# Three transposes of a forward chunk, moved from TensorE to SBUF-to-SBUF DMA

## The chip, the cores and the metric

The kernel runs on all 8 cores of one Trainium2 chip. Each core computes one of the eight sequences on its own; the cores exchange nothing. The metric is the device time in microseconds of the slowest core. A core has five engines that run side by side and meet through semaphores: TensorE (PE, matmul), VectorE (DVE), ScalarE (ACT), GpSimd (POOL) and SyncE (SP). Here SP issues nearly all plain DMAs and POOL the casting and the indirect ones. All of them run on the same 16 DMA engines of the core.

## The reference

One layer of a bidirectional encoder, on x of shape (4096, 1024) per core:

```
h   = RMSNorm(x) * (1 + scale1) + shift1
P   = h @ W_in + b_in                        # columns: u|v, z, x|B|C, dt
y_a = RMSNorm(gelu(u) * (w_s[head] @ LayerNorm(gelu(v)) + b_s))      # per 128-row chunk
y_b = groupRMSNorm((SSD_fwd + SSD_bwd + D * xs) * silu(z))           # Mamba-2 scan, both directions
x1  = x + gate1 * (concat[y_a, y_b] @ W_out)
h2  = RMSNorm(x1) * (1 + scale2) + shift2
out = RMSNorm(x1 + gate2 * HierMoE(h2))      # router on h2: top group of 4, top 2 of 8 experts
```

Three tiles of each 128-row chunk have to be turned from rows-on-partitions to channels-on-partitions before a matmul can contract over the channels: y_a and y_b (each 128 x 1024) ahead of W_out, and h2 (128 x 1024) ahead of the router's weights.

## The kernel before

The program has three stages. First comes a backward pass over the chunks (lines 674 to 1019, to about 823 us): it projects x|B|C, convolves, does the backward scan and both directions' work inside a chunk, and stores y_d, xs, B and C to HBM. Then comes the forward pass over the 32 chunks of 128 rows (lines 1356 to 1374, about 860 to 2000 us): it loads those, adds the forward scan, computes gMLP, the output projection and the router. Last comes the expert stage (lines 1530 to 1589), which gathers rows per expert tile and combines them.

The loop of the forward pass, for chunk c, calls `hload(c + 2)`, `loads(c)`, `zpart(c)`, `gmlp(c)`, `ssd(c)`, then `outp(c - 1)`, and every fourth chunk `router`. `gmlp` ends in the tile ya, `ssd` in yb; each is transposed into one half of yT (two buffers), which is what the output projection in `outp` (L1255) contracts over. `outp` then makes h (named h2 in the program), stores it for the expert stage (L1266), transposes it into h2T and multiplies by the router's weights (L1274).

Before the change the transpose is `transp8` (L1146): eight 128x128 transposes on PE into one PSUM bank (recorded under L1152), followed by one copy out of PSUM: on DVE for ya (L1189) and yb (L1244), on ACT for h (L1269).

The order of work is not written by hand. Every operation is recorded with what it reads and writes and with an estimated duration. `_place` (L182) then runs a greedy plan: on each engine the next operation is the one that can start first, and among those that can start at once the one emitted first. A DMA occupies its issuing queue for its `dur`, then a shared transfer time of bytes / 270 KB per us, then 2.0 us (L256 to 262). The plan's order on each engine is fixed in the program; at run time each engine, and SP's queue too, goes through its list in that order and waits on semaphores. An operation late at run time holds up everything behind it on its engine.

The load of yv (L1069, the 512 KB of y_d for one chunk) has two buffers. The load of chunk c + 2 therefore waits for the last reader of the buffer in chunk c, the multiply that writes yb (L1240). Its first consumer is the add at L1233 on DVE. `wjob` (L985) issues casts of expert weights on POOL during the forward pass, a pair (L993, L995) at a time, and the router scatters the tokens' positions with small indirect DMAs (L1349).

Of the kernel before, what the change touches and what calls it, by code (L numbers as in the profile page):

```python
# [8 lines left out]
BF16 = mybir.dt.bfloat16  # L9
I32 = mybir.dt.int32  # L10
ALU = mybir.AluOpType
AF = mybir.ActivationFunctionType
# [450 lines left out]
def build_nc(S):  # L463
# [43 lines left out]
    out = nc.dram_tensor("out", [S, D], F32, kind="ExternalOutput").ap()  # L507
# [16 lines left out]
    op, dma = P.op, P.dma  # L524
# [621 lines left out]
    def transp8(src, skeys, dst, dkey, cls="S"):  # L1146
        v = P.ps(1, cls)

        def tr(e):
            pb = v.ap().bitcast(BF16)  # L1150
            for k in range(8):
                ins = e.transpose(out=pb[:, k * 128:(k + 1) * 128], in_=src[:, k * 128:(k + 1) * 128], identity=ident_bf)  # L1152
            return ins
        op("pe", tr, reads=skeys + [cbf], writes=[v], dur=tpe(1024, 8))
        return v

    def gmlp(c):
        s, u_, v_ = sm[c % 3], gu[c % 2], gv[c % 2]
        vu = tproj(c, 0)
        op("act", lambda e: e.activation(out=u_[:], in_=vu.ap(), func=AF.Gelu), writes=[vu, u_], dur=1.05, tab="gelu")  # L1160
        vv = tproj(c, 1)
        op("act", lambda e: e.activation(out=v_[:], in_=vv.ap(), func=AF.Gelu, accum_out=s[:, 0:1]), writes=[vv, v_, (s, 0)], dur=1.25, tab="gelu")
        op("act", lambda e: e.activation(out=junk[:], in_=v_[:], func=AF.Square, accum_out=s[:, 1:2]), reads=[v_], writes=[(s, 1), "junk"], dur=1.25)
        op("dve", lambda e: e.tensor_scalar(out=s[:, 2:3], in0=s[:, 0:1], scalar1=1.0 / D, scalar2=None, op0=ALU.mult),
           reads=[(s, 0)], writes=[(s, 2)], dur=0.16)
        op("dve", lambda e: e.tensor_tensor(out=s[:, 3:4], in0=s[:, 2:3], in1=s[:, 2:3], op=ALU.mult), reads=[(s, 2)], writes=[(s, 3)], dur=0.16)
        op("dve", lambda e: e.scalar_tensor_tensor(out=s[:, 4:5], in0=s[:, 1:2], scalar=1.0 / D, in1=s[:, 3:4], op0=ALU.mult, op1=ALU.subtract),
           reads=[(s, 1), (s, 3)], writes=[(s, 4)], dur=0.16)
        rpow(c, 4, 5, 1)
        op("dve", lambda e: e.scalar_tensor_tensor(out=s[:, 6:7], in0=s[:, 2:3], scalar=-1.0, in1=s[:, 5:6], op0=ALU.mult, op1=ALU.mult),  # L1170
           reads=[(s, 2), (s, 5)], writes=[(s, 6)], dur=0.16)
        op("dve", lambda e: e.tensor_scalar(out=v_[:], in0=v_[:], scalar1=s[:, 5:6], scalar2=s[:, 6:7], op0=ALU.mult, op1=ALU.add),
           reads=[v_, (s, 5), (s, 6)], writes=[v_], dur=0.54)
        op("dve", lambda e: e.tensor_tensor(out=v_[:], in0=v_[:], in1=lng_bc[:], op=ALU.mult), reads=[v_, lng_bc], writes=[v_], dur=0.69)
        pm = P.ps(2, "S")

        def mms(e):
            for hh in range(8):
                ins = e.matmul(pm.ap()[:, hh * 128:(hh + 1) * 128], lhsT=wsT_bf[:, hh, :], rhs=v_[:, hh * 128:(hh + 1) * 128], start=True, stop=True)
            return ins  # L1180
        op("pe", mms, reads=[wsT_bf, v_], writes=[pm], dur=tpe(1024, 8))
        op("dve", lambda e: e.tensor_tensor(out=gt[:], in0=pm.ap(), in1=CB[:].rearrange("p h d -> p (h d)"), op=ALU.add),
           reads=[CB], writes=[pm, gt], dur=1.22)
        op("dve", lambda e: e.tensor_tensor(out=gt[:], in0=gt[:], in1=u_[:], op=ALU.mult), reads=[gt, u_], writes=[gt], dur=1.22)
        op("act", lambda e: e.activation(out=junk[:], in_=gt[:], func=AF.Square, accum_out=s[:, 7:8]), reads=[gt], writes=[(s, 7), "junk"], dur=1.25)
        rpow(c, 7, 8, D)
        op("act", lambda e: e.activation(out=ya[:], in_=gt[:], func=AF.Copy, scale=s[:, 8:9]), reads=[gt, (s, 8)], writes=[ya], dur=1.15)
        vt = transp8(ya, [ya], None, None)
        op("dve", lambda e: e.tensor_copy(out=yT[c % 2][:, 0:8, :].rearrange("p k l -> p (k l)"), in_=vt.ap().bitcast(BF16)),  # L1189
           writes=[vt, (yT[c % 2], 0)], dur=0.69)  # L1190

    def zpart(c):
        vz = tproj(c, 2)
# [3 lines left out]
    def ssd(c):  # L1197
        s, y_, xs_, bc = sm[c % 3], yv[c % 2], xsc[c % 2], BCc[c % 2]
        z_ = zs[c % 2]
        yf = y_[:].rearrange("p h d -> p (h d)")  # L1200
        if c > 0:
            vo = P.ps(2, "S")
            cb = cyb[c % 2]

            def mmo(e):
                for g in range(2):
                    ins = e.matmul(vo.ap(g, 1), lhsT=bc[:, 1, g * 128:(g + 1) * 128], rhs=cb[:, g * 512:(g + 1) * 512], start=True, stop=True)
                return ins
            op("pe", mmo, reads=[(bc, 1), cb], writes=[vo], dur=tpe(1024, 2))
            op("dve", lambda e: e.tensor_tensor(out=ytm[:], in0=vo.ap().rearrange("p (h d) -> p h d", d=64), in1=bcl(E_F[:, c, :], [128, 16, 64]),  # L1210
                                                op=ALU.mult), reads=[(E_F, c // CPT)], writes=[vo, ytm], dur=1.22)
        if c < NCH - 1:
            op("dve", lambda e: e.tensor_tensor(out=xw2[:], in0=xs_[:], in1=bcl(W_F[:, c, :], [128, 16, 64]), op=ALU.mult), reads=[xs_, (W_F, c // CPT)],
               writes=[xw2], dur=1.22)
            vS = P.ps(2, "S")

            def mmS(e):
                for g in range(2):
                    ins = e.matmul(vS.ap(g, 1), lhsT=bc[:, 0, g * 128:(g + 1) * 128], rhs=xw2[:, g * 8:(g + 1) * 8, :].rearrange("p h d -> p (h d)"),
                                   start=True, stop=True)  # L1220
                return ins
            op("pe", mmS, reads=[(bc, 0), xw2], writes=[vS], dur=tpe(1024, 2))
            cf_ = cyf[:].rearrange("p h d -> p (h d)")
            if c == 0:
                op("dve", lambda e: e.tensor_copy(out=cf_, in_=vS.ap()), writes=[vS, cyf], dur=1.2)
            else:
                op("dve", lambda e: e.tensor_tensor(out=cyf[:], in0=cyf[:], in1=bcl(dec_F[:, c, :], [128, 16, 64]), op=ALU.mult), reads=[cyf, (dec_F, c // CPT)],
                   writes=[cyf], dur=1.22)
                op("dve", lambda e: e.tensor_tensor(out=cf_, in0=cf_, in1=vS.ap(), op=ALU.add), reads=[cyf], writes=[vS, cyf], dur=1.22)
            nb = cyb[(c + 1) % 2]  # L1230
            op("act", lambda e: e.activation(out=nb[:], in_=cf_, func=AF.Copy), reads=[cyf], writes=[nb], dur=1.05)
        if c > 0:
            op("dve", lambda e: e.tensor_tensor(out=y_[:], in0=y_[:], in1=ytm[:], op=ALU.add), reads=[y_, ytm], writes=[y_], dur=1.22)  # L1233
        op("dve", lambda e: e.tensor_tensor(out=yf, in0=yf, in1=z_[:], op=ALU.mult), reads=[y_, z_], writes=[y_], dur=1.22)
        for g in range(2):
            op("act", lambda e, g=g: e.activation(out=junk[:, 0:512], in_=yf[:, g * 512:(g + 1) * 512], func=AF.Square,
                                                  accum_out=s[:, 9 + g:10 + g]), reads=[y_], writes=[(s, 9), "junk"], dur=0.85)
        rpow(c, 9, 11, 512, 2)
        for g in range(2):
            op("dve", lambda e, g=g: e.tensor_scalar(out=yb[:, g * 512:(g + 1) * 512], in0=yf[:, g * 512:(g + 1) * 512],  # L1240
                                                     scalar1=s[:, 11 + g:12 + g], scalar2=None, op0=ALU.mult),
               reads=[y_, (s, 11)], writes=[(yb, g)], dur=0.45)
        vt = transp8(yb, [(yb, 0), (yb, 1)], None, None)
        op("dve", lambda e: e.tensor_copy(out=yT[c % 2][:, 8:16, :].rearrange("p k l -> p (k l)"), in_=vt.ap().bitcast(BF16)),  # L1244
           writes=[vt, (yT[c % 2], 1)], dur=0.69)

    def outp(c):
        s, x_ = sm[c % 3], xr[c % 3]
# [15 lines left out]
           reads=[x_, (s, 14), G2_bc], writes=[h_], dur=1.28)  # L1264
        op("dve", lambda e: e.tensor_tensor(out=h_[:], in0=h_[:], in1=sh2_bc[:], op=ALU.add), reads=[h_, sh2_bc], writes=[h_], dur=1.22)
        dma("sp", lambda e: e.dma_start(out=h2_d[c * 128:(c + 1) * 128, :], in_=h_[:]), ("h2st", c % 2), reads=[h_], writes=[("h2d", c)], nbytes=1 << 18)  # L1266
        vt = transp8(h_, [h_], None, None)
        t_ = h2T[c % 2]
        op("act", lambda e: e.activation(out=t_[:].rearrange("p k l -> p (k l)"), in_=vt.ap().bitcast(BF16), func=AF.Copy), writes=[vt, t_], dur=1.05)  # L1269
        vl = P.ps(1, "S")  # L1270

        def mml(e):
# [417 lines left out]
```

How the kernel before makes its waits and increments, by code:

```python
                def body(h, e=e, lst=order[e]):  # L373
                    for o in lst:
                        for sem, val in plan[id(o)]:
                            h.wait_ge(sem, val)
                        ins = o.fn(h)
                        if o.is_dma:
                            ins.then_inc(o.dsem, 16)
                        elif o.sig:
                            ins.then_inc(self.esem[e], 1)
                    ck = self.clock[e]
                    for e2 in ENGS:
                        if e2 != e and self.cnt[e2] > ck.get(("e", e2), 0):
                            h.wait_ge(self.esem[e2], self.cnt[e2])
                    for g, (sem, tot, lst) in self.dma_sems.items():
                        if tot > ck.get(("d", g), 0):
                            h.wait_ge(sem, tot)
```

## Time and profile before

| | |
|---|---|
| median of 3 runs | 2603.32 us (2598.89 to 2618.89) |
| profiled execution, slowest core (core 6) | its span is 2598.8 us; the lowest of the three timed runs is 2598.89 us, so hardly any time lies around a span |
| spans of the 8 cores | 2578.4 to 2598.8 us |
| PE / DVE / ACT / POOL busy, share of the span | 65% / 58% / 39% / 15% |
| DMA moved | 400.01 MB, mean 154 GB/s |
| chain that ended last | PE 37%, DMA 26%, issue 13%, DVE 13%, ACT 8% |
| largest DMA in that chain | yv<-y_s, 9% |

Busy shares are averages over three stages of different character, so a stage is read by itself. The chain that ended last is followed back from the last instruction, at each step to what released it. "Issue" is time in which an engine waited for nothing that the profile shows. Matmuls are pipelined and their ends modelled, so PE's busy time is not PE at its peak.

### The profile page before, as it was taken

To read this page: it belongs to the slowest core of one execution; us is meant where nothing else is said; L and a number is where in the kernel's file an instruction comes from. 1 tells how busy PE (TensorE), PEld (TensorE's weight loads), DVE (VectorE), ACT (ScalarE), POOL (GpSimd) and SP (SyncE) were. 2 spreads that over 40 slices of the span, in tenths; PEclk is the share of its full clock that TensorE was granted. 3 is DMA by queue.
4 is the path that set the end of the run, shared out by engine and by line. 5 is a ranking of instruction groups with operands and counts; after the bars stand their busy time and mean duration, and the time that the engine had idled before them with its cause. 6 is when DMAs were issued, how large, how long until landed. Compare 5 with 4: busy or idle time off the path is not lost.

```text
span 2598.8 us, 33363 instructions; the slowest of 8 cores (2578.4 to 2598.8 us)
## 1 busy us (share of the span) xinstructions
PE 1696.9 (65%) x9933; PEld 830.7 (32%) x10115; DVE 1494.4 (58%) x3108; ACT 1022.3 (39%) x1612; POOL 400.6 (15%) x433
## 2 busy tenths in 40 slices
PE   0587767888784787855784757677753477888400
PEld 0343333443342343422331323233331244444200
DVE  2456737774573587654674645567576244444597
ACT  4254544564462454433342423434341233333221
POOL 0000000000000000102010010101011444445462
PEclk9898888899997898878886878888876699999755
DMA  8447886355788644467448464573720668878598
GB/s 219 124 139 193 187 171 179 125 152 132 153 205 164 174 132 123 65 129 68 115 68 112 102 69 95 65 132 77 126 68 29 222 233 278 273 258 267 164 292 277
DMA packets 183073, 400.01 MB, mean 154 GB/s; under 512 B 75858, under 2 KB 88278, under 8 KB 173426
## 3 DMA queue, kind: packets, MB, share of 16 engines
q1 hardware_dynamic: 141650, 250.52, 31.6%
q0 software_dynamic: 41248, 147.36, 30.2%
q8 instruction: 85, 1.39, 0.2%
q14 instruction: 90, 0.74, 0.1%
HBM read 451.87 MB, written 166.77 MB: 238 GB/s over the span
## 4 chain that ended last, share of the span: by engine, by line
PE 37%; DMA 26%; issue 13%; DVE 13%; ACT 8%; SPq 1%; POOL 1%; DVEq 1%; another core or an unknown queue 0%; ACTq 0%; POOLq 0%
DMA yv<-y_s 9%; PE PS L1133 8%; PE PS L1255 7%; PE PS L1492 5%; PE PS L724 4%; DMA y_s<-yt 3%; PE PS L831 3%; DMA wt<-wc_s,IDXW 2%; PE PS L1518 2%; PE PS L1152 2%; DMA xin<-x 2%; PE PS L882 1%; PE PS L883 1%; DMA wo_s<-wob 1%; DMA convw_t<-convw 1%
## 5 line engine op out<-in xcount | busy, mean ns | idle before, releaser
L1133 PE MATMUL PS<-wz,hTc 128*128 128x512 bf16 x1505 | 397.2, 409 | 59.4 <-ACT gu L1160 43.5
L1255 PE MATMUL PS<-wout,yT 128*128 128x512 bf16 x1004 | 264.8, 427 | 147.8 <-DVE rtn L449 135.2
L1133 PEld LDWEIGHTS PS<-wz,hTc 128*128 128x128 bf16 x1536 | 155.6, 104 | 264.1 <-issue 120.3
L1255 PEld LDWEIGHTS PS<-wout,yT 128*128 128x128 bf16 x1024 | 107.9, 107 | 303.2 <-issue 212.9
L1492 PE MATMUL PS<-wt,hsT 128*128 128x512 bf16 x732 | 183.4, 392 | 21.3 <-DMA wt<-wc_s,IDXW 18.5
L1269 ACT ACTIVATE h2T<-PS 128x1024 bf16<-128x1024 bf16 x32 | 32.7, 1023 | 361.0 <-PE PS L1152 361.0
L724 PE MATMUL PS<-hT,winx 128*128 128x512 bf16 x751 | 168.1, 380 | 9.6 <-ACT pre L727 7.9
L1349 POOL DMA_INDIRECT tok_s<-c2t,idx_all x64 | 72.2, 1127 | 546.9 <-DVE lgt L1278 307.5
L1522 DVE TENSOR_TENSOR yst<-PS,gate_bc 128x1024 bf16<-128x1024 f32 x95 | 116.1, 1224 | 51.3 <-PE PS L1518 31.2
L1233 DVE TENSOR_TENSOR yv<-yv,ytm 128x1024 f32<-128x1024 f32 x31 | 37.9, 1223 | 182.9 <-DMA yv<-y_s 182.9
L993 POOL DMA_DIRECT2D wc_s<-w13p x32 | 17.0, 531 | 804.1 <-DVE lgt L1278 203.4
L1484 ACT ACTIVATE hsT<-PS 128x1024 bf16<-128x1024 bf16 x95 | 96.9, 1021 | 95.8 <-PE PS L1152 91.4
L831 PE MATMUL PS<-pre,dgall 128*128 128x512 bf16 x468 | 115.6, 404 | 20.7 <-DVE pre L732 12.4
L882 PE MATMUL PS<-RR,gT 128*128 128x512 bf16 x231 | 95.9, 415 | 45.8 <-ACT Eb L885 14.5
L1495 ACT ACTIVATE s<-PS 128x256 bf16<-128x256 f32 x95 | 36.3, 383 | 210.8 <-PE PS L1492 165.6
L883 PE MATMUL PS<-cbf_t 128*128 128x512 bf16 x256 | 107.3, 419 | 14.0 <-DVE hT L705 11.2
L1518 PE MATMUL PS<-wt,aT 128*128 128x512 bf16 x370 | 96.5, 383 | 30.2 <-DVE aT L1508 25.7
L1474 POOL DMA_INDIRECT wt<-wc_s,IDXW x95 | 95.0, 1000 | 128.5 <-PE PS L1152 50.8
L727 ACT ACTIVATE pre<-PS,bxbc_t 128x512 bf16<-128x512 f32 x96 | 65.9, 687 | 115.7 <-PE PS L724 115.4
L1477 POOL DMA_INDIRECT hst<-h_s,IDXT x95 | 95.7, 1008 | 86.6 <-PE PS L1152 62.3
L1496 DVE TENSOR_TENSOR at<-PS,s 128x256 bf16<-128x256 f32 x95 | 40.2, 424 | 117.7 <-ACT s L1495 97.8
L724 PEld LDWEIGHTS PS<-hT,winx 128*128 128x128 bf16 x768 | 74.6, 98 | 101.8 <-issue 14.8
(299 smaller groups left out, 3455.0 us busy)
## 6 DMA issues: line engine op xcount, KB each, us to landing
wc_s<-w13p POOLq DMA_DIRECT2D x32, 1024.0 KB, 13.8
ys_s<-yst SPq DMA_DIRECT2D x95, 256.0 KB
xin<-x SPq DMA_DIRECT2D x32, 512.0 KB, 5.5
xin<-w_ada SPq DMA_DIRECT2D x32, 512.0 KB, 7.3
y_s<-yt SPq DMA_DIRECT2D x32, 512.0 KB
wc_s<-w2p POOLq DMA_DIRECT2D x32, 512.0 KB, 18.6
xr<-x SPq DMA_DIRECT2D x32, 512.0 KB
yv<-y_s SPq DMA_DIRECT2D x32, 512.0 KB, 9.4
```

The lines of the kernel that those rows point to most:

```text
L724: ins = e.matmul(v.ap(), lhsT=winx[:, k, j * 128:(j + 1) * 128], rhs=hT[:, k, :], start=(k == 0), stop=(k == 7))
L831: ins = e.matmul(v.ap(), lhsT=dgall[:, j, kk, :], rhs=pre[:, j, kk:kk + TL], start=(kk == 0), stop=(kk == 4))
L882: e.matmul(vr.ap(), lhsT=gt_[:, c4 * 2 + d, :], rhs=rr[:, d, q * 512:(q + 1) * 512], start=True, stop=False)
L883: return e.matmul(vr.ap(), lhsT=ident_bf, rhs=mk, start=False, stop=True)
L1133: e.matmul(v.ap(n, 1), lhsT=hT_[:, k, :], rhs=wz[:, k, c0:c0 + 512], start=(k == 0), stop=False)
L1255: ins = e.matmul(vo.ap(n, 1), lhsT=yt_[:, kc, :], rhs=wout3[:, kc, n * 512:(n + 1) * 512], start=(kc == 0), stop=(kc == 15))
L1474: dma("pool", lambda e: e.indirect_dma_start(out=wt[i % NSTR][:], out_offset=None, in_=wc_d[:, :], in_offset=IOA(ap=IDXW[:, t:t + 1], axis=0),
L1477: dma("pool", lambda e: e.indirect_dma_start(out=hst[i % NH][:], out_offset=None, in_=h2_d[:, :], in_offset=IOA(ap=IDXT[:, t:t + 1], axis= ...
L1484: op("act", lambda e: e.activation(out=o_[:].rearrange("p k l -> p (k l)"), in_=v.ap().bitcast(BF16), func=AF.Copy), writes=[v, o_], dur=1.05)
L1492: ins = e.matmul(v.ap(), lhsT=h_[:, k, :], rhs=w_[:, k * 512:(k + 1) * 512], start=(k == 0), stop=(k == 7))
L1518: ins = e.matmul(v.ap(n, 1), lhsT=a_[:, k, :], rhs=w_[:, 4096 + k * 1024 + n * 512:4096 + k * 1024 + (n + 1) * 512], start=(k == 0), stop= ...
L1522: op("dve", lambda e: e.tensor_tensor(out=y_[:], in0=v.ap(), in1=gate2_bc[:], op=ALU.mult), reads=[gate2_bc], writes=[v, y_], dur=1.22)
```

## The change

Each of the three transposes becomes one DMA from SBUF to SBUF with the transpose flag, issued on SP. It reads the 128 x 1024 bf16 tile and writes the 128 x 8 x 128 tile, 256 KB. The PE transposes and the copies out of PSUM go, and with them the PSUM bank that each took. In the plan the new operation is a DMA with `dur` 0.5 and 2^18 bytes. The function `transp8` remains for the expert stage.

```diff
+    def xpose(dst, dkey, src, skeys, group):
+        dma("sp", lambda e: e.dma_start(out=dst, in_=src[:], transpose=True), group, reads=skeys, writes=[dkey], nbytes=1 << 18, dur=0.5)
+
     def gmlp(c):
...
-        vt = transp8(ya, [ya], None, None)
-        op("dve", lambda e: e.tensor_copy(out=yT[c % 2][:, 0:8, :].rearrange("p k l -> p (k l)"), in_=vt.ap().bitcast(BF16)),
-           writes=[vt, (yT[c % 2], 0)], dur=0.69)
+        xpose(yT[c % 2][:, 0:8, :], (yT[c % 2], 0), ya, [ya], ("yTa", c % 2))
...
-        vt = transp8(yb, [(yb, 0), (yb, 1)], None, None)
-        op("dve", lambda e: e.tensor_copy(out=yT[c % 2][:, 8:16, :].rearrange("p k l -> p (k l)"), in_=vt.ap().bitcast(BF16)),
-           writes=[vt, (yT[c % 2], 1)], dur=0.69)
+        xpose(yT[c % 2][:, 8:16, :], (yT[c % 2], 1), yb, [(yb, 0), (yb, 1)], ("yTb", c % 2))
...
-        vt = transp8(h_, [h_], None, None)
         t_ = h2T[c % 2]
-        op("act", lambda e: e.activation(out=t_[:].rearrange("p k l -> p (k l)"), in_=vt.ap().bitcast(BF16), func=AF.Copy), writes=[vt, t_], dur=1.05)
+        xpose(t_[:], t_, h_, [h_], ("h2T", c % 2))
```

## Rows read from the trace of the kernel before

**Rows 1.** The page, part 1: engine, busy us (share of the span), instructions.

```profile
PE 1696.9 (65%) x9933; PEld 830.7 (32%) x10115; DVE 1494.4 (58%) x3108; ACT 1022.3 (39%) x1612; POOL 400.6 (15%) x433
```

**Rows 2.** Windows: the three stages; busy us by engine, granted clock, DMA share, GB/s.

```profile
0.00:823.00 823.00, 569.96 (x3676) 285.00 (x3742) 473.65 (x764) 398.32 (x711) 37.34 (x76) 0.91 0.67 165
860.00:2000.00 1140.00, 781.09 (x4120) 364.61 (x4195) 704.26 (x1862) 448.36 (x637) 90.36 (x100) 0.82 0.51 96
2000.00:2600.00 600.00, 323.16 (x2056) 170.05 (x2094) 313.29 (x475) 167.66 (x255) 272.86 (x257) 0.81 0.74 245
```

**Rows 3.** Waits, 860 to 2000 us, DVE, PE, SP: us in total, times, longest.

```profile
DVE yv L1233 <- DMA yv<-y_s: 182.9, 15, 34.2
...
PE PS L1255 <- DVE rtn L449: 135.2, 8, 32.2
...
SPq L376 <- DVE yb L1240: 114.1, 26, 31.5
```

**Rows 4.** Groups of instructions by line: what is removed.

```profile
L1269 ACT ACTIVATE h2T<-PS 128x1024 bf16<-128x1024 bf16 x32 | 32.7, 1023 | 361.0 <-PE PS L1152 361.0
...
L1152 PE MATMUL PS<-cbf_t,ya 128*128 128x128 bf16 x256 | 23.4, 245 | 39.2 <-ACT ya L1187 18.3 <-DVE rtn L451 11.1 <-ACT junk L1260 5.0
...
L1189 DVE COPY yT<-PS 128x1024 bf16<-128x1024 bf16 x32 | 22.1, 689 | 16.6 <-PE PS L1152 15.7 <-issue 0.9
L1244 DVE COPY yT<-PS 128x1024 bf16<-128x1024 bf16 x32 | 21.9, 685 | 7.8 <-PE PS L1152 7.2 <-issue 0.6
...
L1152 PE MATMUL PS<-cbf_t,yb 128*128 128x128 bf16 x256 | 21.5, 233 | 26.0 <-DVE ytm L1210 17.7 <-DVE rtn L449 3.9 <-DVE sm L1167 2.4
L1152 PE MATMUL PS<-cbf_t,h 128*128 128x128 bf16 x256 | 21.3, 231 | 12.0 <-DVE rt L1309 6.0 <-DVE rtn L449 3.8 <-DVE runc L1340 1.5
```

**Rows 5.** Line L1069, the yv load: issue ns min/median/max, and its landing.

```profile
L1069 SPq DMA_DIRECT2D yv<-y_s x32: 319/320/1062, 822.6 to 1912.6; - x32
...
DMA to landing us min/median/max: 3.4/9.4/39.2
```

**Rows 6.** Timeline of DVE and SP at one chunk: start us, us, instruction.

```profile
1418.37 0.88 DVE L1240 TENSOR_SCALAR yb<-yv,sm 128x512 bf16<-128x512 f32 x2
...
1423.96 1.22 DVE L1233 TENSOR_TENSOR yv<-yv,ytm 128x1024 f32<-128x1024 f32 x1
...
1419.31 0.32 SPq L1069 DMA_DIRECT2D yv<-y_s  x1
```

**Rows 7.** Timeline of DVE and PE after a long stall, and its window.

```profile
1394.31 1.23 DVE L1233 TENSOR_TENSOR yv<-yv,ytm 128x1024 f32<-128x1024 f32 x1 [34.17 <-DMA yv<-y_s]
...
1396.29 9.45 PE L1255 MATMUL PS<-wout,yT 128*128 128x512 bf16 x31 [32.21 <-DVE rtn L449]
...
1355.00:1395.00 40.00, 9.02 (x53) 4.42 (x52) 3.20 (x7) 4.61 (x6) 1.28 (x3) 0.65 0.96 56
```

**Rows 8.** Line L711 (hT_s store): issue ns; line L866 (C_s store): landing.

```profile
L711 SPq DMA_DIRECT2D hT_s<-hT x32: 519/734/6148, 96.2 to 692.5; - x32
...
DMA to landing us min/median/max: 6.6/17.3/28.0
```

**Rows 9.** DMA queues: two rows of 860:2000 us, one of 100:800.

```profile
q1 hardware_dynamic: 36076, 78.12, 24.5%
...
wc_s<-w2p POOLq DMA_DIRECT2D x19, 512.0 KB, 20.1
...
q1 hardware_dynamic: 70972, 85.76, 39.9%
```

**Rows 10.** Timeline of DVE and PE at the last chunk.

```profile
1965.25 0.88 DVE L1240 TENSOR_SCALAR yb<-yv,sm 128x512 bf16<-128x512 f32 x2
...
1967.39 0.69 DVE L1244 COPY yT<-PS 128x1024 bf16<-128x1024 bf16 x1 [0.61 <-PE PS L1152]
...
1966.28 1.01 PE L1152 MATMUL PS<-cbf_t,yb 128*128 128x128 bf16 x8 [2.00 <-DVE rtn L435]
1968.61 8.12 PE L1255 MATMUL PS<-wout,yT 128*128 128x512 bf16 x31 [1.32 <-DVE sm L456]
```

## The prediction

> **What bounds the kernel now.** I read the stages first, then the forward pass alone: who waits there, what the removed work costs, and what the DMA queues are doing.
>
> The engine totals hide the answer: DVE is busy for 58% of the span [rows 1], but by stage this is a kernel of three parts [rows 2]. The change touches only the middle one, the forward pass from 860 to 2000 us, with 32 chunks in 1140 us, 35.6 us each. There no engine is near full: PE is busy 781 us, DVE 704, ACT 448. What stands out among the waits is one DMA: the add at L1233 waited 182.9 us for yv, 15 times in 31 chunks [rows 3]. Without that time DVE is busy for 704 / (1140 - 183) = 74%. So DVE's own chain is the second bound, and the arrival of yv the first.
>
> Why yv is late can be seen at one chunk. The load goes out on SP the moment yb is written, because yb's multiply is the last reader of the buffer, and its consumer on DVE comes only 4.65 us later in the written order [rows 6]. The least landing time of these loads is 3.4 us, the median 9.4, the worst 39.2 [rows 5]. SP waited 114.1 us for that same multiply [rows 3]. In the worst case DVE stood still for 34.2 us, and PE behind it for 32.2 us [rows 7]; in that stretch the DMA engines were busy for 0.96 of the time and moved only 56 GB/s. The cast of expert weights (19 jobs in this stretch, the second DMA of each landing after 20.1 us) runs through the whole stretch [rows 9]. The pass is therefore sensitive to what is put in front of yv on SP and on the DMA engines. That is where this change puts work.
>
> **The change part by part.**
>
> Removed, per chunk: 24 PE transposes, two DVE copies, one ACT copy. DVE loses 22.1 + 21.9 = 44.0 us, and the waits for PE ahead of these copies, 15.7 + 7.2 = 22.9 us [rows 4]; together 66.9. ACT loses 32.7 us; it is 39% busy, so I count nothing: DVE's work covers it, and without that cover it would be worth the 32.7. PE loses 66.2 us of modelled time in three groups [rows 4]; PE is not what the chunk waits for once yv is excluded, so again nothing, at most part of 66.2. Of DVE's 66.9 I take its busy share outside the yv waits: 66.9 x 0.74 = **-49 us**. Ends: 0 and -67.
>
> Added: three SP issues per chunk, 96 in all, and the time from issue to landing. No transposing DMA is in this trace, so its price is bounded.
> - Issue on SP: 0.32 us for a plain tile [rows 5], 0.73 us median for the hT_s store, which like the transpose moves 256 KB in 1024 pieces of 128 bf16 [rows 8]; the worst of those was 6.1. I take 0.73, the row with the same pieces.
> - Time on the 16 DMA engines: the low end is a plain tile of 128 packets at the forward pass's mean, 0.245 x 1140 x 16 / 36076 = 0.124 us a packet, so 0.99 us. The high end is 1024 pieces at the mean of the stage before, where pieces are small: 0.399 x 700 x 16 / 70972 = 0.063 us, so 4.0 us [rows 9]. I take the middle, 2.5.
> - Landing: 3.4 us (the least yv load) to 17.3 (median of C_s, 256-byte pieces in a busy stretch); I take 6.6, the least of C_s [rows 5, 8]. The old way from yb to the output projection took 1966.1 to 1968.6, 2.5 us [rows 10]. The plan that writes the order counts 0.5 + 0.97 + 2.0 = 3.5 us for the new DMA, so consumers are placed as if it landed then.
>
> Where it goes:
> 1. *In front of yv.* The transpose of yb and the yv load become ready on the same event, and the plan gives a tie to the operation emitted first, the transpose. The load starts 0.73 us later, with 2.5 us of transfer ahead of it: 3.2 us. In the 15 chunks that already wait this counts in full, 15 x 3.2 = 48. In the others there is 4.65 - 3.4 = 1.2 us of slack where the consumer is placed close, which I take to be half: 8 x 2.0 = 16. Together **+64 us**. Ends: 15 x (0.32 + 0.99) = 20, and 15 x 4.7 + 8 x 3.5 = 99. The transpose of ya waits on SP too; behind it are the next chunk's loads, which nothing waits for in this trace but yv. That of h sits beside the h_s store, which waits for the same tile: only its issue counts, 0.73 us of SP, covered by SP's own 114 us of waiting.
> 2. *PE in front of outp and of the logits.* PE runs in order, so a transpose later than the planned 3.5 us stops it. The weight jobs fill 19 x 20.1 = 382 us, a third of the stretch, so 11 chunks. There I expect the 9.4 us of yv's median, 5.9 us late; half of it falls in the yv wait of the same moment. 11 x 3 = **+33 us**; 0 if these land as planned.
> 3. *The last chunk,* where nothing overlaps: yb and h in series, 0.73 + 6.6 - 2.5 = 4.8 us each, **+10 us** (ends +2 and +31).
>
> Sum: -49 + 64 + 33 + 10 = +58 us. The profiled execution took 2598.8 us, 4.5 under the median of 2603.3, so 2657 there and **2661** for the median; I say 2660.
>
> One rule speaks against the change. The row: eight transposes and their copy take 1.0 and 0.69 us at the last chunk [rows 10]. The Trainium skill ("VectorE: DVE Perf Modes", The three transpose paths) has 390 ns for a 128x128 transpose on TensorE and 1309 ns by the DMA crossbar, and advises TensorE where a PSUM destination will do. By it, an estimate: eight blocks in a row take 10.5 us where I took 6.6, the sum is 8 us higher at the last chunk alone, and the choked rival below is likelier. The skill also speaks the other way ("Advanced Engine Details and Errata", X-Bar Transpose): transposing DMAs as fast as regular ones, at 350 to 400 GB/s. By it a tile takes an estimated 0.7 us, item 1 is 15 x 1.4 + 8 x 0.2 = 23, the sum +17, and the first rival is likelier. No row here decides between the two.
>
> **The rivals.**
>
> *Faster: it lands in time.* If issue and transfer are at their low ends (0.32 and 0.99 us) and landing is near 3.4, item 2 is 0, item 1 is +20 and item 3 +2, against -67: 2603 - 45 = 2558. There is more to gain: in the long stalls the copy that releases outp sits on DVE behind L1233, and PE waits with it [rows 7]. A transpose that lands before the stall lets PE do its 9.45 us meanwhile; 8 such stalls [rows 3] give up to another 76, down to 2482. It decides if a transpose lands within the planned 3.5 us. For it: the least yv load does so with twice the bytes. Against it: the 9.4 us median.
>
> *Much slower: the transposes choke the queue.* If each lands like C_s, at 17.3, outp waits 17.3 - 3.5 = 13.8 us in each of 32 chunks, 442 us with the gain gone: 3045. If at 12, 8.5 x 32 = 272, less the 183 of yv waits that overlap: about 2690. The middle is 2860. For it: 1024 small pieces per tile, three tiles a chunk, 96 x 4.0 = 384 us of all 16 engines on top of the 0.51 x 1140 = 581 they are busy now. It decides when a landing passes some 10 us. A transfer that falls apart into single elements would be far worse still; I give that 1 in 100, inside this case.
>
> *No change:* the gain on DVE and the delay of yv cancel, 2603, within 26 us.
>
> **How the numbers follow.** Forecast 0.40; faster 0.25; choked 0.15; no change 0.20. One per cent, 26 us, is about what can be told from no change. Forecast and choked are slower: 0.55. The forecast's own range is 2630 to 2720. The range of 8 in 10 reaches into both rivals: 2545 leaves out the deepest third of the faster case (0.08), 2860 the upper half of the choked one (0.08).
>
> **What would show it.** In the profile after: L1152 with ya, yb and h gone, L1189, L1244 and L1269 gone; DVE down by 44 us in the forward pass, ACT by 33. Item 1: the yv load issued a microsecond or more behind yb's multiply, with the transpose before it, and L1233 waiting in more than 15 chunks. Item 2: PE waiting in front of L1255 and L1274 for a DMA into yT and h2T. DMA share of the stretch: 0.51 plus 96 x 2.5 / 1140 = 0.72. I am wrong if L1233's wait does not grow, or if the transposes land in some 3 us; wrong in size if SP's issue of one takes several microseconds.

## The result, and the profile after

The changed kernel took 2500.14 us (median; 2495.72 to 2510.2), the kernel before 2608.74 us beside it: ratio 0.9577, 95% interval 0.9537 to 0.9618, so 4.2% or some 110 us faster. The prediction said 2660. Timed once more at the end, beside the kernel before: 0.9628 (0.9576 to 0.9681). In some executions the cores of one half of the chip show a lower granted clock and take longer (one of the kernel before: 2777 us, clock 0.74 there and 0.85 on the other half); the ratios here leave these out.

The stages of the changed kernel (columns as in [rows 2]; the forward pass now ends about 1900 us):

```profile
860.00:1900.00 1040.00, 735.22 (x3458) 321.05 (x3458) 649.01 (x1739) 424.75 (x607) 81.49 (x94) 0.84 0.75 132
1900.00:2497.00 597.00, 326.28 (x2113) 169.73 (x2113) 323.42 (x542) 168.44 (x258) 275.73 (x263) 0.81 0.73 247
```

The expert stage kept its length (600 and 597 us, [rows 2]); the forward pass lost the time. Its DMA share rose from 0.51 to 0.75; 0.72 was predicted. That is 0.75 x 1040 - 0.51 x 1140 = 199 us of the DMA engines for 96 tiles, 2.1 us each, where I had taken 2.5. It is an estimate: it takes all other transfers to last as long as before.

The waits of the changed kernel, 860 to 1900 us, on DVE, PE and SP (columns as in [rows 3]):

```profile
DVE yv L1234 <- DMA yv<-y_s: 151.9, 18, 36.5
DVE xr L1257 <- PE PS L1254: 73.2, 20, 9.3
...
PE PS L1254 <- DMA yT<-yb: 164.4, 16, 34.8
...
PE PS L1272 <- DMA h2T<-h: 30.6, 5, 21.2
...
SPq L376 <- DVE xr L1257: 240.4, 30, 17.7
SPq L376 <- ACT ya L1190: 177.9, 27, 32.6
```

Both stops that item 2 announced are there: PE waits for yT and for h2T to land. The stops for yv did not grow: 182.9 us in 15 before [rows 3], 151.9 in 18 now. PE's 135.2 us in front of the output projection for DVE [rows 3] are gone; the wait for the DMA stands in their place.

The new DMA: issue on SP, ns min/median/max, by tile, and the landing of all three in us:

```profile
L1158 SPq DMA_TRANSPOSE yT<-ya x32: 1216/1231/13135, 886.3 to 1876.7; - x32
L1158 SPq DMA_TRANSPOSE yT<-yb x32: 1215/1317/15238, 908.1 to 1878.5; - x32
L1158 SPq DMA_TRANSPOSE h2T<-h x32: 1323/1577/18036, 930.0 to 1899.6; - x32
...
DMA to landing us min/median/max: 3.1/6.8/45.7
```

The median landing is 6.8 us (over the 76 of 96 whose landing the profile shows); 6.6 was taken. The issue was taken too low: 0.73 us, and the medians are 1.2 to 1.6, the longest 18 in a stretch in which the DMA engines are full. One such stretch is the next (window, columns as in [rows 2], where the DMA share counts a transfer whole where it starts and so can pass 1; then DVE, SP and PE, as start, us, instruction):

```profile
1213.00:1250.00 37.00, 2.37 (x6) 0.87 (x7) 1.43 (x2) 2.23 (x2) 0.00 (x0) 0.57 1.18 91
...
1199.71 13.13 SPq L1158 DMA_TRANSPOSE yT<-ya  x1
...
1201.23 0.88 DVE L1241 TENSOR_SCALAR yb<-yv,sm 128x512 bf16<-128x512 f32 x2
...
1219.32 2.91 SPq L1158 DMA_TRANSPOSE yT<-yb  x1
1222.28 5.54 SPq L1069 DMA_DIRECT2D yv<-y_s  x1
...
1228.35 18.04 SPq L1158 DMA_TRANSPOSE h2T<-h  x1
...
1247.63 9.30 PE L1254 MATMUL PS<-wout,yT 128*128 128x512 bf16 x32 [34.79 <-DMA yT<-yb]
1248.57 1.23 DVE L1234 TENSOR_TENSOR yv<-yv,ytm 128x1024 f32<-128x1024 f32 x1 [36.52 <-DMA yv<-y_s]
```

PE is busy for 2.4 of these 37 us and DVE for 1.4; a stretch of the kernel before has 9.0 and 3.2 of 40 [rows 7]. The transpose of ya holds SP for 13 us from 1199.71, so that of yb leaves 17.2 us and the yv load 20.2 us behind yb's multiply. The output projection stands until yT lands, the add until yv does.

What sits in front of yv's load, at another chunk of the changed kernel (yb's multiply on DVE, then SP):

```profile
1320.37 0.88 DVE L1241 TENSOR_SCALAR yb<-yv,sm 128x512 bf16<-128x512 f32 x2
...
1321.93 1.22 SPq L1158 DMA_TRANSPOSE yT<-yb  x1
1323.20 0.56 SPq L1069 DMA_DIRECT2D yv<-y_s  x1
```

So the transpose does go first, as item 1 said, and the load leaves 1.95 us behind the multiply's end (0.06 in [rows 6]). That chunk is a mild one: over 30 chunks on all eight cores the load leaves 5.2 us behind in the mean and 2.6 in the median, where the kernel before has 0.16 and 0.07.

One core is a small sample: in the changed kernel the first to the last yb take 934 to 970 us by core. The table therefore gives means over the eight cores, from the first yb to the last, in us. DVE's stops are split by what they wait for; the last column is the rest: DVE at work, and the short gaps between instructions that are no stops. Kernels of one group stand together. Between groups one and the same kernel differs (the changed kernel: 945.0 and 980.2), so small differences between groups say nothing.

```
kernel                         yb to yb   DVE stops: yv     PE    ACT    DVE's own
before                          1055.6            160.6  120.1   49.8      715.2
changed                          945.0            153.0   88.0   42.5      653.3
b3 (before, plan hardly moved)  1084.1            187.1  123.4   49.2      715.0
b1 (before, another plan)        973.5            192.6   25.9   41.3      701.3
f3 (before, order kept, less)   1043.3            184.6  107.7   52.6      687.6
f4 (changed, order kept, more)   989.7            155.7   93.0   43.6      688.2
g1 (changed, yv planned later)   993.0              0.0  304.7   30.9      647.9
g2 (before, yv planned later)    967.9             85.1  112.1   40.9      710.5
e8 (changed, yv load first)      996.6            143.8  141.0   36.7      664.0
changed, at the end              980.2            180.7   98.8   38.5      653.6
```

From before to changed: 110.6 us shorter, of which DVE's own time 61.9, PE 32.1, yv 7.6, ACT 7.3. That is where the time went by bookkeeping; the experiments ask what caused it.

### The profile page after: what moved, and what is told of

It reads as the page before. It is cut to its first block, busy times and chain, and to the rows that moved or that the text cites. A ratio compares the mean times of both kernels' runs of the same rounds, so it can differ in the third digit from the quotient of the medians.

```text
span 2497.3 us, 31937 instructions; the slowest of 8 cores (2450.8 to 2497.3 us)
## 1 busy us (share of the span) xinstructions
PE 1646.4 (66%) x9347; PEld 776.9 (31%) x9347; DVE 1445.5 (58%) x3044; ACT 994.6 (40%) x1578; POOL 393.8 (16%) x433
## 4 chain that ended last, share of the span: by engine, by line
PE 36%; DMA 30%; issue 11%; DVE 11%; ACT 8%; SPq 3%; DVEq 0%; POOL 0%; ACTq 0%; POOLq 0%
PE PS L1254 8%; PE PS L1490 6%; DMA yT<-yb 5%; PE PS L1133 5%; DMA h2T<-h 4%; DMA wt<-wc_s,IDXW 3%; PE PS L831 3%; DMA y_s<-yt 3%; PE PS L1516 3%; PE PS L724 3%; DMA wo_s<-wob 2%; DMA out<-xc 2%; PE PS L882 1%; DMA x_s<-xr 1%; DMA xin<-x 1%
## 5 line engine op out<-in xcount | busy, mean ns | idle before, releaser
L1133 PE MATMUL PS<-wz,hTc 128*128 128x512 bf16 x1536 | 409.2, 415 | 59.4 <-ACT gu L1163 42.3
L1188 ACT ACTIVATE junk<-gt 128x1024 bf16<-128x1024 f32 x32 | 33.8, 1057 | 374.5 <-DVE gt L1187 278.5
L882 PE MATMUL PS<-RR,gT 128*128 128x512 bf16 x256 | 106.2, 415 | 57.9 <-DVE hT L705 21.6
L1234 DVE TENSOR_TENSOR yv<-yv,ytm 128x1024 f32<-128x1024 f32 x31 | 37.9, 1222 | 152.0 <-DMA yv<-y_s 151.9
```

Source lines behind the costliest of these rows:

```text
L882: e.matmul(vr.ap(), lhsT=gt_[:, c4 * 2 + d, :], rhs=rr[:, d, q * 512:(q + 1) * 512], start=True, stop=False)
L1133: e.matmul(v.ap(n, 1), lhsT=hT_[:, k, :], rhs=wz[:, k, c0:c0 + 512], start=(k == 0), stop=False)
```

## The experiments

The theories. *Work*: the time removed from DVE, PE and ACT is the gain. *Meeting*: PE stood 39.2 + 26.0 + 12.0 = 77 us in front of the transposes [rows 4], in a fixed order, and no longer meets them. *Order*: the plan places every operation anew after any edit, and the new order happens to be better. The experiments ran in five groups; the kernel before ran beside each (medians 2646, 2650, 2626, 2661 and 2656 us).

**One or two tiles at a time** (e1 to e4). Edit, here for e1: yb and h go back to the old path.

```diff
-        xpose(yT[c % 2][:, 8:16, :], (yT[c % 2], 1), yb, [(yb, 0), (yb, 1)], ("yTb", c % 2))
+        vt = transp8(yb, [(yb, 0), (yb, 1)], None, None)
+        op("dve", lambda e: e.tensor_copy(out=yT[c % 2][:, 8:16, :]..., in_=...), dur=0.69)
...
```

> Only ya is transposed by DMA; yb and h stay on TensorE. Meeting theory (the gain comes from PE no longer stopping, in its fixed order, in front of the transposes until their source is there): before, PE stood idle for 39 us ahead of ya's transposes, 26 ahead of yb's, 12 ahead of h's, half of all for ya; so about half of the 108 us, 2545 to 2565. Work theory (the gain is the removed busy time): DVE loses 22 of 44 us of copies, so about 2555 as well, with DVE busy down by 22. Order theory (the plan just happens to be better): no relation to the share, anything between 2500 and 2620.

> Only yb is transposed by DMA. Meeting theory: a third of the idle time is yb's (26 of 77 us), but the output projection now waits on PE for this DMA (164 us in the changed kernel), so little is left: 2560 to 2610. Work theory: 22 of 44 us of DVE copies, 2555. Order theory: no relation to the share.

> Only h is transposed by DMA; the copy that goes is ACT's. Meeting theory: 12 of 77 us of PE's idle time, 2585 to 2600. Work theory: DVE loses nothing, ACT 33 us at 39% busy, so 2600 to 2610. Order theory: no relation.

> ya and h by DMA, yb on TensorE with its DVE copy. If the wait of the output projection for the DMA of yb costs what it shows (164 us, of which most lies beside the yv wait), this beats the changed kernel: 2470 to 2500. If that wait only covers time in which DVE waits for yv anyway, it is slower than the changed kernel by yb's share, 2520 to 2550. Order theory: no relation.

Measured: ya alone 0.9556 (0.9475 to 0.9636), yb alone 0.9631 (0.9548 to 0.9714), h alone 0.9497 (0.9418 to 0.9575), ya and h 0.9881 (0.9822 to 0.994). Each alone gives about what all three give together, and the two that gain 4.4 and 5.0% alone give 1.2% together. h takes nothing from DVE and gains most. No sum of shares has this form: work and meeting fall as sole causes.

**The order alone** (b1, b4, b3, b2): every instruction of the kernel before, no transposing DMA. In b1 what reads a copy of a transposed tile counts as ready 2.6 us later in the plan, in b2 4.2 us later; in b4 that holds for h alone; in b3 the plan takes the two DVE copies for 0.75 us instead of 0.69.

```diff
-                x.ready = max(x.ready, o.t1 + lag)
+                x.ready = max(x.ready, o.t1 + lag + o.hold)
...
+        o.hold = 2.6
```

> The kernel before with all its instructions (TensorE transposes and copies, no transposing DMA); only the list scheduler's estimate changes: what reads a copy of a transposed tile counts as ready 2.6 us after the copy's planned end, about the 3.5 us that the changed kernel's plan allows from tile to landing. So every engine gets an order near that of the changed kernel while no work is removed. Order theory (the gain is the new order of the engines, above all that outp and logits matmuls are placed later behind their tiles): 0.95 to 0.98 of the kernel before, 2480 to 2560 us for a before of 2600 to 2646. Meeting theory (TensorE's stops in front of the transposes themselves cost the time): the transposes still stand in TensorE's order, so 0.99 to 1.02. Work theory (DVE's and ACT's removed copies): 1.0, since no copy is removed.

> The kernel before with all its instructions; only what reads the copy of h's transposed tile (the router's logits matmul) counts in the plan as ready 2.6 us after the copy's end. It is the order-only twin of the kernel with h alone transposed by DMA (0.950). Order theory: 0.94 to 0.98. Meeting theory: TensorE still stops in front of the transposes of h, ya and yb, 0.99 to 1.01. Work theory: 1.0.

> The kernel before with all its instructions; only the list scheduler's estimate of the two copies on VectorE changes from 0.69 to 0.75 us, which moves about 170 matmul groups of 2592 in TensorE's order and means nothing for any wait by design. It measures how far the time scatters with the order alone. Order theory in its plain form (any edit of the plan gives a time drawn from a spread of several per cent): away from 1.0 by 1 to 4 per cent, either sign. Meeting and work theories: 1.0 within 1 per cent.

> The kernel before with all its instructions and the copies' readers planned 4.2 us behind the copies' end (2.6 gave 0.962, 0 is the kernel before). Distance theory: more distance does no harm and may help a little, 0.945 to 0.97. Luck theory (2.6 happened to give a good order): anywhere between 0.96 and 1.02.

Measured: b1 2538.81 us, 0.9616 (0.9522 to 0.971); b4 0.9792 (0.9719 to 0.9865); b3 1.0015 (0.9955 to 1.0074); b2 0.9834 (0.9725 to 0.9942). So the order alone, with all the work kept, can give as much as the whole change. A nudge (b3) gave nothing, and more distance (b2) less than some (b1): distance in itself is not what counts.

b1 against b3, which takes as long as the kernel before, in the same group. Waits of b3, 912 to 1991 us, DVE and PE:

```profile
DVE yv L1233 <- DMA yv<-y_s: 205.5, 14, 36.6
DVE lgt L1278 <- PE PS L1274: 33.1, 8, 5.9
DVE xr L1258 <- PE PS L1255: 32.2, 15, 4.8
...
PE PS L1255 <- DVE sm L1167: 147.1, 8, 34.4
```

and of b1, 908 to 1889 us:

```profile
DVE yv L1234 <- DMA yv<-y_s: 202.8, 17, 41.1
...
DVE xr L1260 <- PE PS L1257: 20.3, 13, 4.3
...
PE PS L1179 <- DVE gv L1174: 139.0, 8, 37.7
```

The stops for yv are the same. What changed is the work that is left when one ends: in b3 eight stops of PE, 147.1 us, end at the output projection (L1255), in b1 eight, 139.0 us, at the small mixing matmul (L1179). The rows show why. One stop in b3 (DVE, PE):

```profile
1284.88 1.23 DVE L1233 TENSOR_TENSOR yv<-yv,ytm 128x1024 f32<-128x1024 f32 x1 [36.64 <-DMA yv<-y_s]
1286.02 0.68 DVE L1244 COPY yT<-PS 128x1024 bf16<-128x1024 bf16 x1
...
1286.85 8.51 PE L1255 MATMUL PS<-wout,yT 128*128 128x512 bf16 x32 [34.42 <-DVE sm L1167]
```

and a chunk of b1, one in which nothing stops for yv (DVE):

```profile
1293.81 0.88 DVE L1241 TENSOR_SCALAR yb<-yv,sm 128x512 bf16<-128x512 f32 x2
...
1295.55 0.69 DVE L1245 COPY yT<-PS 128x1024 bf16<-128x1024 bf16 x1
...
1303.81 1.22 DVE L1234 TENSOR_TENSOR yv<-yv,ytm 128x1024 f32<-128x1024 f32 x1
```

The copy that completes yT (L1244, in b1 L1245) and the add that waits for yv stand on the same engine. In b3 the copy comes behind the add, so 8.5 us of matmul are still to do when the stop ends; in b1 it comes 8 us ahead. By the table DVE's stops for PE fall from 123.4 to 25.9, which is 97.5 of the 110.6 us by which b1 is shorter than b3.

Counted over the profiled core of every kernel whose yb is still copied by DVE, this one feature nearly sorts the orders (the kernels ran in different groups, and in f3, e4, e1 and e3 work is gone too):

```
kernel    ratio    copy ahead of the add   stops for yv over 5 us with the copy behind
before    1             7 of 30                 10 of 10
b3        1.0015        5 of 30                 11 of 11
f3        0.9856        7 of 30                 11 of 11   (order of before, work cut)
e4        0.9881       19 of 30                  2 of 6
b2        0.9834       23 of 30                  3 of 10
b4        0.9792       21 of 30                  6 of 12
g2        0.9700       24 of 30                  2 of 6
b1        0.9616       25 of 30                  2 of 11
e1        0.9556       30 of 30                  0 of 10
e3        0.9497       30 of 30                  0 of 7
```

Why h alone by DMA gains most, though it takes nothing from DVE, is then no riddle: its plan has the copy first in all 30 places. No run changed this place alone, so it is a strong mark of the good orders and not a proof.

**Other plans for the changed kernel** (e6, e7): the same instructions, the transposing DMA priced at 1.4 us from issue to landing, as the old path was, or at the measured 6.7, in place of 3.5.

```diff
-                    o.t1 = dma_free + 2.0
+                    o.t1 = dma_free + (2.0 if o.tail is None else o.tail)
...
+        o.tail = 1.0   # e6: nbytes=27000, dur=0.3;  e7: tail 2.9, nbytes=675000, dur=1.3
```

> The changed kernel with all its instructions; only the list scheduler's price of a transposing DMA changes: 0.3 us of SP, 0.1 of transfer and 1.0 behind it, 1.4 us in all, which is what the old path of transpose and copy counted for, in place of 3.5. Distance theory (the gain is that readers of the transposed tile stand further behind it in every engine's fixed order, as in the kernel before with its copies planned 2.6 us later, 0.962): with the distance gone and landings of 6.8 us all of the gain is lost, 1.00 to 1.06 of the kernel before. Work theory (copies and transposes gone from DVE, ACT and PE): the work stays removed, 0.95 to 0.98.

> The changed kernel with all its instructions; the plan's price of a transposing DMA is what the trace of the changed kernel shows: 1.3 us of SP, 2.5 of transfer, 2.9 behind it, 6.7 us from issue to landing in place of 3.5. Distance theory: outp and logits matmuls stand further behind and TensorE's waits for landing tiles (164.4 and 34.1 us in the changed kernel) shrink: 0.93 to 0.955 of the kernel before. Work theory: no change against the changed kernel, 0.955 to 0.965.

Measured: e6 0.9601 (0.9515 to 0.9688), e7 0.9781 (0.9713 to 0.9849). The wrong price does as well as the plan's, the true one worse. The distance theory that I had formed from b1 falls in both.

**The work alone, at a fixed order** (f3, f4 and its repetition). f3: the plan and every engine's order of the kernel before; from the third chunk on a transpose and its copy move 1 of 8 blocks. The other blocks keep an earlier chunk's values, so tokens go to other experts than in the reference; from the last yb to the end it took 628 us in the mean of the cores, before 629. f4: every engine's order of the changed kernel; DVE gets 39 us back.

```diff
# f3
+        nk = 8 if c < 2 else 1
+        vt = transp8(ya, [ya], None, None, nk=nk)
...
# f4
+        def twice(e):
+            e.tensor_tensor(out=dumT[:], in0=pm.ap(), in1=CB[:]..., op=ALU.add)
+            return e.tensor_tensor(out=gt[:], in0=pm.ap(), in1=CB[:]..., op=ALU.add)
+        op("dve", twice, reads=[CB], writes=[pm, gt], dur=1.22)
```

> The kernel before with its own plan and exactly its order on every engine; from the third chunk on each of the three transposes moves 1 of its 8 blocks and each copy 128 of its 1024 columns (the other columns keep the values of an earlier chunk, so the routing is not the reference's; read the forward pass, not the expert stage). So the work of transposes and copies goes nearly away while no order, no wait and no DMA changes. Work theory at fixed order (the removed time of DVE, ACT and PE is what the change gains): 60 to 100 us shorter from first to last yb than the kernel before (1072 us). Order theory: at most 25 us shorter. Mixed: in between.

> The changed kernel with exactly its order on every engine; the add of PSUM and CB (L1185, 1.22 us) runs twice in each chunk, the first time into a tile that nobody reads, so VectorE gets back 39 us of the 44.0 that the change took from it. Work theory: 30 to 45 us slower than the changed kernel. Order theory: under 15 us slower, VectorE has idle time beside the stops for yv.

> The changed kernel itself, once more, beside its twin with VectorE's time given back. Expected: 0.950 to 0.965 of the kernel before.

> The kernel of f4 again (order of the changed kernel, VectorE's add L1185 twice, +39 us of VectorE), now on the same chip and beside the changed kernel. Work theory (in the changed kernel's order VectorE's time is on the path nearly one for one): 30 to 45 us slower than the changed kernel, 0.967 to 0.977 of before. Order theory (VectorE has room, its time is not the path in this order either): under 15 us slower.

Measured: f3 0.9856 (0.9799 to 0.9913), that is 38 us less (23 to 53). The first to the last yb took 1043.3 us, where before and b3, from other groups, have 1055.6 and 1084.1. f4 took 2575.29 and 2557.97 us, with no interval. In its repetition it took 0.9735 (0.9676 to 0.9794) and the changed kernel beside it 0.9628 (0.9576 to 0.9681): 0.0107 x 2656 = 28 us for 39 us of DVE, with some 21 to either side. At that rate DVE's whole 61.9 us would be worth 44, an estimate. So the work counts in both orders, with some 40 of the 110 us; the theory of work alone had 60 to 100 for f3. And in the changed kernel's order 0.0265 x 2656 = 70 us of the gain (55 to 86) are there with 39 of the copies' 44.0 us given back.

**The work back as dead weight** (e5): the changed kernel, with PE transposes and copies of a tile that is ready, their results unused.

```diff
+        dummy(c, "dve", om)        # transp8 of hTc, copy to dumT
         xpose(yT[c % 2][:, 8:16, :], (yT[c % 2], 1), yb, [(yb, 0), (yb, 1)], ("yTb", c % 2))
...
```

> The changed kernel with the removed work put back as dead weight: per chunk three groups of 8 TensorE transposes of a tile that is already there, two copies on VectorE of 0.69 planned us and one on ScalarE of 1.05, each through a PSUM bank of the same class, results unused; the DMA transposes stay. Nothing waits for a late tile any more, but the work of the kernel before is done. Work theory: all of the gain is lost, 0.99 to 1.01 of the kernel before. Meeting theory: most of the gain stays, 0.96 to 0.98. Order theory: no relation, anywhere from 0.94 to 1.0, since the plan is another once more.

Measured: one execution that can be compared, 2574.63 us beside a median of 2632.09 of the kernel before, 0.978, no interval. By it about half of the gain went. The added operations made another plan, so it does not part work from order.

**The place of yv** (e8, g1, g2). e8 emits the yv load ahead of yb's transpose, which undoes item 1. In g1 (changed) and g2 (before) the plan lets yv land 10 us later, so the add moves back.

```diff
# e8
+        if c + 2 < NCH:
+            yload(c + 2)
         xpose(yT[c % 2][:, 8:16, :], (yT[c % 2], 1), yb, [(yb, 0), (yb, 1)], ("yTb", c % 2))
...
# g1, g2
+        o.tail = 12.0     # on the yv load; 2.0 otherwise
```

> The changed kernel with the yv load of chunk c+2 put ahead of yb's transpose in the program (item 1 of the prediction: the transpose holds SP for 1.3 us and takes DMA time ahead of that load). Prediction's price of item 1, 3.2 us a chunk where the load is late: 18 stopped chunks of about 8.4 us, so 20 to 60 us faster than the changed kernel, 0.935 to 0.95 of the kernel before. Rival: the load lands late because of the weight casts' transfers and not because of 1.3 us of SP: 0.955 to 0.965, with the sum of DVE's waits for yv within 20 us of 151.9.

> The changed kernel with all its instructions; only the plan's landing time of the yv load goes from 2.0 to 12.0 us behind the transfer. In the trace of before and after the add at L1233 of chunk c+2 stands right behind yb of chunk c, whose end starts its load: it is placed as if the load landed in under 4 us, although its result is not needed until one chunk later. Theory A (yv's stops come from this placement): the add moves some 8 us back, the sum of DVE's stops for yv falls from 151.9 to under 110, and the time is 0.92 to 0.945 of before. Rival (the stops come from the choked DMA engines whatever the place of the add, or PE's order behind it turns worse): within 0.955 to 0.985.

> The kernel before with all its instructions and the same longer planned landing of yv (12.0 in place of 2.0 us behind the transfer). Theory A: DVE's stops for yv fall from 182.9 to under 130, 0.95 to 0.98 of before. Rival: 0.99 to 1.01.

Measured: e8 0.9796 (0.9688 to 0.9903), with 143.8 us of stops for yv, where the changed kernel has 153.0 and 180.7. Putting the load first neither shortens the stops clearly nor the time, which rather grew: both ranges expected were lower. The load now leaves 2.8 us behind the multiply in the mean of the cores, 5.2 in the changed kernel, but the plan gave every engine another order as well, so e8 does not measure item 1 alone. g1 0.9721 (0.9548 to 0.9895): the stops for yv are gone to the last one, and nothing is gained. g2 0.97 (0.9411 to 0.9989), the stops halved.

Where g1's stops went (waits 924 to 1948 us on DVE and PE; then one stretch on SP and PE, and its window):

```profile
DVE xr L1258 <- PE PS L1255: 285.0, 21, 47.4
...
PE PS L1255 <- DMA yT<-yb: 159.7, 9, 39.5
...
1235.65 20.38 SPq L1159 DMA_TRANSPOSE yT<-ya  x1
1256.12 11.32 SPq L1159 DMA_TRANSPOSE yT<-yb  x1
...
1284.01 8.66 PE L1255 MATMUL PS<-wout,yT 128*128 128x512 bf16 x32 [39.48 <-DMA yT<-yb]
...
1244.00:1284.00 40.00, 0.53 (x3) 0.06 (x2) 1.31 (x3) 2.31 (x2) 0.00 (x0) 0.57 1.23 49
```

The same 40 us stand still; now PE waits for yT, held by two transposes that keep SP for 31.7 us. It begins with a weight cast and the router's eight scatters on POOL, at 1226.76 and 1231.58 to 1242.07. The stop belongs to that stretch, not to yv; with the transposes on the DMA engines there are two tiles that can be caught in it. What in the stretch is slow, the cast or the scatters, was not tried.

## Why the prediction was wrong

**The change's prices** were near: landing 6.8 us for 6.6, DMA share 0.75 for 0.72, 2.1 us of the DMA engines for 2.5. Only SP's issue was off, 1.2 to 1.6 for 0.73. Neither estimate from the Trainium skill was met: the 10.5 us worked out from "VectorE: DVE Perf Modes" (The three transpose paths) is above the median landing of 6.8, the 0.7 us of transfer worked out from "Advanced Engine Details and Errata" (X-Bar Transpose) a third of the 2.1 estimated above.

**DVE, -49:** the sign was right and the size about so. At a fixed order 39 us of DVE are worth 28 us (f4), and nearly all the work, PE's and ACT's too, 38 (f3). DVE's own time fell by 61.9, more than the copies' 44.0.

**Item 1, +64: this step failed.** "In the 15 chunks that already wait this counts in full." The load does go out later, by more than the 3.2 us taken (5.2 in the mean of the cores), and more chunks wait (18 for 15), yet the stops did not grow (160.6 to 153.0 over eight cores). The prediction had named that as its sign of being wrong. It held two things fixed that moved. The first is the landing: from issue to landing the yv load took 10.8 us in the mean before and 7.6 after, over the 120 and 75 of 240 loads whose landing the profiles show. In the long stop above the load leaves 20.2 us late and lands 26.2 us after that, and the add waits 36.5; the load behind the stop in [rows 7] left at once, landed after 39.2 and cost 34.2. The second is the place of the add, the 4.65 us of slack: the new order puts 8.6 us of DVE's work between the multiply and the add, the old one 4.8 (means of the cores). That a long stop ends with the choked stretch, and not a fixed time behind the load's issue, fits these rows and g1; no run moved the load alone at a fixed order, so the two shares are not parted.

**Item 2, +33:** the stops came, and DVE's wait behind the output projection rose, from 46.9 us (the same wait in the kernel before, 860 to 2000 us) to 73.2 on the profiled cores, and from 46.2 to 60.7 in the mean of the cores. DVE's wait for the logits stayed (30.2 and 29.4). So some 14 of the 33 came. And the stops took the place of stops that were there: PE's 135.2 us ahead of L1255 [rows 3] fell away, and the waits behind L1152 [rows 4] too. I added the new wait and left the old one standing: this step failed too. In all DVE's stops for PE fell by 32.1 us.

**Item 3, +10:** right. From the last yb to the last logits on DVE it took 1987.55 - 1965.25 = 22.3 us before and 1906.72 - 1877.54 = 29.2 now, +6.9. In the kernel before:

```profile
1987.55 0.20 DVE L1278 TENSOR_TENSOR lgt<-PS,br_bc 128x36 f32<-128x36 f32 x1 [0.26 <-PE PS L1274]
```

and in the changed kernel:

```profile
1877.54 0.88 DVE L1241 TENSOR_SCALAR yb<-yv,sm 128x512 bf16<-128x512 f32 x2
...
1906.72 0.20 DVE L1276 TENSOR_TENSOR lgt<-PS,br_bc 128x36 f32<-128x36 f32 x1 [3.06 <-PE PS L1272]
```

**What the sum did not have.** Without items 1 and 2 it is -49 + 10 = -39. f3, which has no transposing DMA, bears on the -49 alone and measures 38 us. The other 70 us or so are the order, by difference, and f4 keeps as much with the time of DVE's copies back (PE's and ACT's work is not). The sum had no term for it: it put a price on each edit and left all other work where it stood, although the plan places everything anew. What a better order was worth stood in the faster rival ("in the long stalls the copy that releases outp sits on DVE behind L1233, and PE waits with it", up to 76 us), but tied to a condition on the landing. A rough estimate over the plans tried says the same: six plans of the kernel before average 0.983 (1, b1, b2, b3, b4, g2), five of the changed kernel 0.970 (itself, e6, e7, e8, g1). The difference, 1.3% or 33 us, would be the change, but the plans of each kind scatter by 1.6% and 1.0%, so it is known to some 0.8% only. The rest of the 4% would be that before stands at the slow end of its kind and the changed kernel at the fast end of its own.

**The rivals.** The time fell on the faster one (2482 to 2558), but by luck and not by its condition: the median landing is 6.8 us, not under 3.5, and in the long stops shown above the transposed tile does not come ahead. PE doing the output projection before the stop is what b1 shows, without any DMA. "Choked" is there in eight or so stretches and costs little, because these stood still before. The maximum landing is 45.7 us.

**Open:** what is good in the changed kernel's own order. It has no copy of yb to stand behind the add, yet its PE still waits through the long stops, for yT to land; and its plans differ by 2% (e6, e7) with nothing found that sorts them.

**The best version** was h alone by DMA, 2496.72 us, 0.9497 (0.9418 to 0.9575); its interval meets the changed kernel's, so it is faster than before, and not shown to be faster than the change.

## What to carry to other kernels

Where a planner writes the order, an edit is two changes, its work and a new order; vary the plan of both kernels without the edit before you put a gain or a loss down to it. Here a load that left 5 us later did not lengthen the wait for it: it landed sooner behind its issue, and its reader had moved. Price a delay against both. And where one stretch held everything, moving its first victim let the next one take the stop (g1). And when you add a wait, look for the wait at the same place that it replaces.

## What the runs showed of the hardware

A DMA_TRANSPOSE of a 128 x 1024 bf16 tile takes SP 1.2 to 1.6 us to issue (medians by tile), four times the yv load's 0.32 [rows 5], and up to 18.0 in a full stretch (20.4 in g1), with all that is queued behind it on SP. It moves small pieces, as the page of the profile shows for the whole kernel:

```profile
DMA packets 284443, 425.09 MB, mean 170 GB/s; under 512 B 177236, under 2 KB 189656, under 8 KB 274802
```

Before, 75858 were under 512 B: 101378 more for 96 tiles, 1056 each, which is one for each 128 elements of the 131072 and 32 besides.
